# Rotated query and key rows moved in 2 transfers a tile, and narrower waits, in a hybrid attention encoder layer

**Profiler page.** How to read it: one execution, slowest core, us unless ns; L and a number is a source line. 1 busy time by engine, 2 the same in 40 slices (tenths; PEclk the granted TensorE clock), 3 DMA queues, 4 the chain that set the end, 5 groups by cost and what they waited for, 6 DMA issues and landing times.

```text
span 2008.8 us, 33127 instructions; the slowest of 8 cores (2003.6 to 2008.8 us)
## 1 busy us (share of the span) xinstructions
PE 1897.4 (94%) x12002; PEld 1094.7 (54%) x12002; DVE 1000.0 (50%) x1388; ACT 753.3 (37%) x1070; POOL 187.2 (9%) x281
## 2 busy tenths in 40 slices
PE   4999989998889999999999999999999999999996
PEld 1444445554445555556666644666654566644565
DVE  3654221334664544554666631466631366643677
ACT  4622101107877777766222200122210122233565
POOL 5610000000000000001000000000000000001000
PEclk9999999999999999999999999999999999999998
DMA  9762234362004435557444444444444464444613
GB/s 224 223 131 43 44 64 80 55 121 55 29 2 87 82 75 85 88 96 130 74 74 75 76 74 82 75 77 80 73 72 77 82 107 74 68 75 82 114 44 126
DMA packets 64862, 170.57 MB, mean 85 GB/s; under 512 B 11200, under 2 KB 25792, under 8 KB 64576
## 3 DMA queue, kind: packets, MB, share of 16 engines
q0 software_dynamic: 34992, 125.58, 37.8%
q1 hardware_dynamic: 29456, 42.60, 6.9%
q10 hardware_dynamic: 256, 0.26, 0.0%
HBM read 279.29 MB, written 8.39 MB: 143 GB/s over the span
## 4 chain that ended last, share of the span: by engine, by line
PE 82%; DVE 6%; ACT 4%; issue 3%; DMA 2%; SPq 2%; DVEq 0%; POOL 0%; ACTq 0%; POOLq 0%
PE ps L375 82%; ACT big L805 4%; DVE big L1082 3%; DVE big L1094 2%; DMA big<-xo 1%; SPq L1672 1%; DMA big<-big 1%; SPq L1711 1%; DVE big L1085 0%; POOL big L1624 0%; DVE big L1091 0%; ACTq L946 0%; ACT L805 0%; ACTq L944 0%; SPq L1663 0%
## 5 line engine op out<-in xcount | busy, mean ns | idle before, releaser
L375 PE MATMUL ps<-big 128*128 128x342 bf16 (+5 forms) x12002 | 1897.4, 325 | 99.4 <-DVE big L1082 44.7
L375 PEld LDWEIGHTS ps<-big 128*128 128x128 bf16 (+1 forms) x12002 | 1094.7, 98 | 901.4 <-issue 191.4
L805 ACT ACTIVATE big<-big 128x1024 f32<-128x1024 f32 (+9 forms) x574 | 428.1, 765 | 873.7 <-DVE big L1082 682.5
L1082 DVE TENSOR_TENSOR big<-big 128x342 bf16<-128x342 f32 (+8 forms) x470 | 307.6, 676 | 158.6 <-ACT big L805 125.3
L1085 DVE SCALAR_TENSOR_TENSOR big<-big 128x1024 f32<-128x1024 f32 (+1 forms) x228 | 258.3, 1133 | 214.2 <-ACT big L805 204.6
L805 ACT ACTIVATE big<-ps 128x684 bf16<-128x684 f32 (+1 forms) x432 | 293.9, 710 | 170.6 <-PE ps L375 142.9
L1082 DVE TENSOR_TENSOR big<-ps,big 128x1026 f32<-128x1026 f32 (+7 forms) x271 | 214.3, 808 | 253.6 <-PE ps L375 230.5
L1082 DVE TENSOR_TENSOR big<-big,ps 128x342 f32<-128x342 f32 (+1 forms) x96 | 82.8, 865 | 246.2 <-PE ps L375 244.3
L1615 POOL DMA_DIRECT2D big<-wup x88 | 46.5, 528 | 544.1 <-PE ps L375 509.9
L805 ACT ACTIVATE big<-ps,big 128x512 bf16<-128x512 f32 x50 | 34.2, 686 | 139.0 <-PE ps L375 139.0
L1615 POOL DMA_DIRECT2D big<-wo x48 | 25.4, 529 | 478.2 <-PE ps L375 459.3
(11 more groups left out here) (25 smaller groups left out, 54.6 us busy)
## 6 DMA issues: line engine op xcount, KB each, us to landing
big<-wup POOLq DMA_DIRECT2D x88, 512.0 KB, 5.1
big<-wo POOLq DMA_DIRECT2D x48, 512.0 KB, 6.0
big<-wdn POOLq DMA_DIRECT2D x32, 480.0 KB, 4.9
big<-xa SPq DMA_DIRECT2D x24, 512.0 KB, 4.2
big<-xo SPq DMA_DIRECT2D x16, 512.0 KB, 11.0
big<-wg POOLq DMA_DIRECT2D x16, 512.0 KB, 12.9
big<-wdn POOLq DMA_DIRECT2D x16, 448.0 KB, 4.8
y<-big SPq DMA_DIRECT2D x32, 192.0 KB, 1.9
```

The costliest lines, as they stand in the source:

```text
L375: return pe.matmul(out, lhsT=lhsT, rhs=rhs, start=start, stop=stop)
L805: return ac.activation(out=out, in_=in_, func=func, **kw)
L1082: return ve.tensor_tensor(out=out, in0=a, in1=b, op=op)
```

**Starting point.**

| | before |
|---|---|
| median of 3 runs | 2010.71 us (2009.47 to 2011.61) |
| profiled execution: time, span of its slowest core | 2010.31 us, 2008.8 us |
| spans of the 8 cores | 2003.6 to 2008.8 us |
| PE (TensorE matmul) busy | 1897.4 us, 94% |
| DVE (VectorE) busy | 1000.0 us, 50% |
| ACT (ScalarE) busy | 753.3 us, 37% |
| PE waited for DVE line L1082, in total | 44.7 us in 34 waits, the longest 8.4 us |
| PE waited for ACT line L805, in total | 27.6 us in 45 waits |
| PE waited for DVE line L1094, in total | 4.9 us in 17 waits |
| granted TensorE clock, mean over the span | 0.992 of full |

**Reference program.**

```python
# BATCH 4, SEQ 2048, D_MODEL 2048; 8 heads, 2 components of 64 each, value dim 128
a = rms_norm(h, g_mix)
z = a @ w_in                                   # q, k, v, u, v_gmlp
q = q.reshape(B, S, 8, 2, 64); k = k.reshape(B, S, 8, 2, 64)
# rotary on the first 16 of each 64 (rotate-half form, 8 + 8)
rotated = concat([r1 * cos - r2 * sin, r2 * cos + r1 * sin], -1)
s = einsum('bqhcd,bkhcd->bhcqk', q, k) / 8
pr = softmax(s, -1)
att = pr[:, :, 0] - lam * pr[:, :, 1]
attn_out = rms_norm(einsum('bhqk,bkhd->bqhd', att, v), g_subln) * (1 - lambda_init)
h = h + concat([attn_out, spatial_gating(...)], -1) @ w_out
h = h + conv_glu_ffn(rms_norm(h, g_ffn), w_up, conv_w, conv_b, w_down)
gate = sigmoid(rms_norm(h, g_ple) @ w_ple_gate)
return rms_norm(h + (p @ w_ple_up) * gate, g_final)
```

**Change tried.** Tile 0 and tile 1 of keys and queries get another order of rows: component (0 or 1), then rotary dimension, then head. A staging buffer's 64 rows of one component then go to 8 partitions and 8 heads of kT or qT in one DMA; a tile takes 2 DMAs instead of 16. The inverse frequencies are laid out to match. Two waits of TensorE on key tiles of rotated pieces ("rope") become waits on the last read of PSUM ("cos"). In attention, VectorE's copy of the banks 4 and 5 waits for the weighted sums ("o") only, and the wait for the row sums ("sum") stands behind the copy.

```diff
@@ -320,8 +320,10 @@
             a = sum(1 + (i + 1) % 2 for i in range(n))
             return side[a:] if n == 31 else side[a:a + 1 + (n + 1) % 2]
 
-        def rope_pieces(which):
-            return [(64 * (ch % 2) + 48 + 8 * which, ch // 2, ch * 8, 8) for ch in range(16)]
+        def rope_pieces(dst, src, which, c, x0, n):
+
+            d0 = 64 * c + 48 + 8 * which
+            return dst[d0:d0 + 8, :, x0:x0 + n], src[64 * c:64 * c + 64, 0:n]
 
         def rest_pieces(j):
             out = []
@@ -471,7 +473,7 @@
                 for t in range(2):
                     b = 2 * (blk % 3) + t
                     if blk == 3:
-                        pe.wait_ge(*d_x.at(("rope", 0, 1)))
+                        pe.wait_ge(*d_x.at(("cos", 0)))
                     elif b < 4:
                         pe.wait_ge(*a_x.at(("v", vbank_before(32, b))))
                     else:
@@ -493,7 +495,7 @@
                     if t >= 2:
                         pe.wait_ge(*d_g.at(("u", t - 2)))
                     else:
-                        pe.wait_ge(*d_x.at(("rope", 3 - t, 1)))
+                        pe.wait_ge(*d_x.at(("cos", 3 - t)))
                     own_tile((16, 24)[half] + t % 4, t, "u")
                 if half == 1:
                     pe.wait_ge(*d_g.at(("u", 7)))
@@ -900,9 +902,9 @@
 
 
             ac.wait_ge(*d_g.at(("rot", 2, 1)))
-            for n, (d0, hh, s0, m) in enumerate(rope_pieces(1)):
-                ac.dma_start(out=qT[d0:d0 + m, hh, 0:NT], in_=KS[1][s0:s0 + m, 0:NT]).then_inc(
-                    *ks_out[1].mark(("q", 1) if n == 15 else None, 16))
+            for c in range(2):
+                dst, src = rope_pieces(qT, KS[1], 1, c, 0, NT)
+                ac.dma_start(out=dst, in_=src).then_inc(*ks_out[1].mark(("q", 1) if c else None, 16))
 
 
             def row_log(u, c):
@@ -1374,11 +1376,13 @@
                 ts2(RM, ps[:, 7, 0:NB], 1.0 / 128, EPS, ALU.mult, ALU.add).then_inc(*d_n.mark(("rm", u)))
 
             def take_sums(u):
+                ve.wait_ge(*pe_o.at(("o", 16 * u + 15)))
+                if u:
+                    ve.wait_ge(*d_n.at(("sq3", u - 1)))
+                copy(XO, ps[:, 4:6, 0:NB]).then_inc(*d_n.mark(("xo", u)))
                 ve.wait_ge(*pe_o.at(("sum", 2 * u + 1)))
                 if u:
-                    ve.wait_ge(*d_n.at(("sq3", u - 1)))
                     ve.wait_ge(*pe_o.at(("row", u - 1, 1)))
-                copy(XO, ps[:, 4:6, 0:NB]).then_inc(*d_n.mark(("xo", u)))
                 split3(ps[:, 6, 0:NB], 0, ("s3", u))
 
             def project(b, j):
@@ -1672,6 +1676,15 @@
                     sp.dma_start(out=kT[d0:d0 + m, hh, col:col + 512], in_=KB[i][s0:s0 + m, :]).then_inc(
                         *kb_out[i].mark(kb_n[0] if n == len(pieces) - 1 else None, 16))
                 kb_n[0] += 1
+
+            def move_rotated(blk, which):
+                i = kb_n[0] % 6
+                col = (1024 if blk < 2 else 0) + XB[blk][1] * 512
+                sp.wait_ge(*d_x.at(("rope", blk, which)))
+                for c in range(2):
+                    dst, src = rope_pieces(kT, KB[i], which, c, col, 512)
+                    sp.dma_start(out=dst, in_=src).then_inc(*kb_out[i].mark(kb_n[0] if c else None, 16))
+                kb_n[0] += 1
                 if kb_n[0] > 26:
                     kb_out[i].mark("all", 0)
 
@@ -1702,7 +1715,7 @@
             sp.dma_start(out=posi[:, 0:NT], in_=pos_d[1]).then_inc(*pos_in.mark(1, 16))
             for blk in range(4):
                 for which in range(2):
-                    move_keys(rope_pieces(which), blk, ("rope", blk, which))
+                    move_rotated(blk, which)
             sp.wait_ge(*pe_k.at(("k", 1, 1)))
             const("bias", biash, bsb_d)
 
@@ -1712,7 +1725,9 @@
                         *ks_out[s].mark(("q", t) if n == len(pieces) - 1 else None, 16))
 
             sp.wait_ge(*d_g.at(("rot", 2, 0)))
-            move_queries(0, rope_pieces(0), 0)
+            for c in range(2):
+                dst, src = rope_pieces(qT, KS[0], 0, c, 0, NT)
+                sp.dma_start(out=dst, in_=src).then_inc(*ks_out[0].mark(("q", 0) if c else None, 16))
             for t in range(2, 8):
                 sp.wait_ge(*d_g.at(("q", t)))
                 move_queries((2, 0, 1, 2, 0, 1)[t - 2], rest_pieces(t - 2), t)
@@ -1800,7 +1815,7 @@
     lncols = ca(np.stack([cols(sq("gmlp_ln_g")), cols(sq("gmlp_ln_b"))], axis=1))
     gsub = ca(sq("g_subln").reshape(128, 1))
     lamv = rep(np.stack([sq("lambda_q1"), sq("lambda_k1"), sq("lambda_q2"), sq("lambda_k2")]))
-    invf = np.tile((500000.0 ** (-np.arange(0, 16, 2, dtype=np.float32) / 16)).astype(np.float32), 16).reshape(128, 1)
+    invf = np.tile(np.repeat((500000.0 ** (-np.arange(0, 16, 2, dtype=np.float32) / 16)).astype(np.float32), 8), 2).reshape(128, 1)
 
     def ftiles(w):
 
@@ -1811,7 +1826,7 @@
 
         return ca(w.reshape(4, 4, 128, 2, 512).transpose(3, 0, 2, 1, 4).reshape(2, 4, 128, 2048))
 
-    perm = [ch * 64 + i for ch in range(16) for i in range(8)] + [ch * 64 + 8 + i for ch in range(16) for i in range(8)]
+    perm = [64 * (2 * hh + c) + 8 * k + i for k in range(2) for c in range(2) for i in range(8) for hh in range(8)]
     perm += [ch * 64 + 16 + i for ch in range(16) for i in range(48)]
     perm = np.array(perm)
     wq, wk = ftiles(w_in[:, 0:1024][:, perm]), ftiles(w_in[:, 1024:2048][:, perm])
```

**Predicted.** The prediction took TensorE, busy 94% of the span, as the bound, so only its removable idle time counts: keys 6.9 + queries 4.2 + attention 10.4 = 21.5 us, giving 1989.2 us, range 1984 to 2000.

**Outcome.** Faster: a run takes 1.6% less time than it did.

| | before | after |
|---|---|---|
| median | 2010.18 us | 1978.41 us |
| ratio | | 0.9838 (95% interval 0.9819 to 0.9857) |
| span of the profiled slowest core | 2008.8 us | 1976.9 us |
| median span of the 8 cores | 2005.5 us | 1971.9 us |
| PE busy on that core | 1897.4 us | 1886.5 us |

The account below looks back on a forecast made before the run.

Parts of the forecast that it names:

- three places: Keys, queries and attention: idle time of TensorE that the change can take away, 6.9, 4.2 and 10.4 us.
- attention: Hand-over between units: VectorE's copy starts 0.6 us sooner, TensorE's 0.78 us wait shrinks; 0.45 us on 23 units, 10.4 us.
- some of it comes back as waits for the exponentials: Attention units: part of the 0.6 us sooner start is lost to such waits, so 0.45 us a unit is given.
- The keys: End of the keys: of TensorE's 8.43 us idle, 5.5 + 1.4 = 6.9 us go with the narrower wait.
- The queries: Query tiles: 2 issues instead of 16 free the buffer in time; TensorE's 4.16 us loss goes, 4.2 us.
- The fear that would have made it slower: Query buffers: transfer lands at 25 us, not about 5, holding TensorE about 10 us longer; some 2023 us; slower 0.02.

**Why the prediction was right in direction and too small.**

The change made the kernel 32 us faster (2010.2 to 1978.4 us); 21.5 were forecast. **The main cause of the gain is VectorE's early copy in attention:** with it alone the kernel took 1993.8 us (ratio 0.9905 to the kernel before, which took 2012.3 us beside it), and with everything but it 1997.3 (0.9929, 2011.9 beside it).

*Where the time would go was right.* The prediction named three places where TensorE stood idle behind VectorE: the end of the keys, the query tiles, and the hand-over between two units of attention. All three gained, and runs with one part of the change at a time show which part gained what.

*The term that failed is attention: 0.45 us a unit, 10.4 us; measured were 0.82 us a unit, 18.8 us on 23.* That is the step that failed. It was made too small twice. First, the time by which the copy could start sooner was put at 0.6 us, from the end of the loads of the row sums' weights; the copy really starts 0.78 us sooner, 0.24 us behind the first of those loads and 0.17 us before the last has ended (620.41 against 620.58). So the loads didn't mark the end of the weighted sums that the copy waits for. Second, a quarter of it was taken off because "some of it comes back as waits for the exponentials". Nothing came back. The one longer wait for ScalarE that TensorE has in each unit is the same 0.68 us with and without the early copy. ScalarE had room: its own wait for VectorE's result behind the chain went from 0.93 us to 0.42 with the early copy alone. Of the 0.8 us a unit, TensorE's waits make 0.6 (0.15 and 0.77 before, 0.31 after) and its busy time 0.16. That the chain behind the copy has no slack was shown directly: 0.61 us of work put into it lengthened TensorE's wait by 0.63 us and the 23 units by 14.2 us.

*The keys: 6.9 us forecast, 8.5 measured.* The wait shrank by 6.8 us (8.43 to 1.65), as forecast. What was missing is the granted clock: behind the wait TensorE ran at half clock (1.2 GHz) for a while. The first gating tile then took 9.1 us (269.45 to VectorE's step at 278.51) against 7.2 after (263.67 to 270.91), 1.8 us that no wait shows. The narrower wait brings all of this alone; the 2 DMAs a tile alone bring 5.8 us, because TensorE then still waits 2.85 us for a piece to be written that it doesn't need.

*The queries: 4.2 us forecast, 4.9 measured, close by luck: two errors that nearly cancel.* The 4.16 us were read from the slowest core, core 7, where the wait was longest; on six others it was 2.0 to 3.2 us and on core 2 3.8. On core 7 that stretch gained 7.1 us: 4.2 of wait and about 3 of half clock (from TensorE's restart to VectorE's next step 10.1 us instead of 7.0). With fewer issues the buffers are free before they are wanted, and the DMAs alone bring the whole 4.9 us.

*The half clock was left out of the sum altogether, without a reason.* That it costs time of its own is shown by the fillers: matmuls that nobody reads, put into the two waits with every wait kept, made the kernel faster by 0.27% (0.16 to 0.37), and the clock stayed at 1.00. By the spans, where 33.6 us were gained and 21.5 forecast, attention makes 8.4 us of the difference, the keys 1.6, the queries 0.7, the stretch up to the first copy 0.5 and the end 2.2; 1.0 us was lost ahead of the first rotation. The Trainium skill, in "TensorE: Matmul & The Clock Gate", section "HAM oscillation — how this bites in real kernels", says that a TensorE kept waiting between tiles is throttled again and starts the next tile cold; the trace agrees, with 25 matmuls instead of 30 in 4 us of fully busy time behind the keys' wait.

*The fear that would have made it slower*, that a transfer from 64 partitions into 8 lands late (25 us instead of about 5), came true in part and at no cost. By the semaphore updates in the traces, the two transfers of the first rotated query tile had landed 7.1 to 8.4 us behind the first issue (8 cores), and those of the second 11.0 to 12.5 us; 5 to 6 had been taken. VectorE wants the first buffer again 8.5 us behind that issue, so the margin was 0.1 us on core 3, where its wait of 0.84 us is put down to the transfer, and up to 1.4 us elsewhere. The second buffer is wanted some 14.5 us behind its first issue, so 2 us and more were left there.

*What stays open.* Of the 2.2 us gained between the 24th copy and the end, some 1.6 are a short spell at half clock in the gate stage, behind a wait of 2.02 us that every kernel has. In the one profiled execution of each, it stands on all 8 cores before and on 2 after, but on 4 with the early copy alone and on 5 with everything but it. Cores with the spell take 1120.7 us in this stretch and cores without it 1119.1 (early copy), or 1121.3 and 1119.6 (late copy). Nothing of the change acts there, so that the change takes the spell away isn't shown, and part of the 2.2 us can be chance. The other 0.5 us come with the early copy; why isn't shown.

**What to carry to other kernels.**

When a copy only reads what one group of matmuls wrote, let it wait for that group, and put the wait for the next group behind the copy: in a chain that TensorE waits for at every unit, 0.8 us is worth 18 on 23 units. Before discounting such a gain because another engine might be next, look at whether that engine is itself waiting for the first one. For a wait of TensorE of some microseconds add the half clock behind it, read on several cores: compare the matmuls per microsecond before and behind the wait, since busy time hides it.

**What the runs showed of the hardware.**

Whether the clock falls behind a wait isn't settled by the wait's length alone. In the kernel after, cores 7 and 1 have the same wait of 2.02 us in the gate stage; in the 3 us in which TensorE restarts (1822.7) and the 3 us behind them the clock stays at 1.00 on core 7 and is 0.74 and then 0.69 on core 1, with 14 matmuls in place of 21 in the second 3 us (first fence core 7, second core 1):

```profile
1822.00:1825.00 3.00, 2.26 (x9) 1.45 (x10) 1.77 (x4) 0.64 (x1) 2.02 (x4) 1.00 1.05 208
1825.00:1828.00 3.00, 3.00 (x21) 1.81 (x19) 1.09 (x3) 2.81 (x6) 0.00 (x0) 1.00 1.07 209
```

```profile
1822.00:1825.00 3.00, 2.28 (x5) 1.43 (x6) 1.14 (x2) 0.60 (x1) 2.00 (x4) 0.74 1.05 209
1825.00:1828.00 3.00, 3.00 (x14) 1.52 (x14) 1.54 (x3) 2.81 (x6) 0.00 (x0) 0.69 1.07 203
```

With the narrower key waits alone, a wait of 2.88 us in the query tiles left the clock at 1.00 on core 6, and one of 2.18 us on core 2 was followed by a spell at half clock.

The issue of an SBUF-to-SBUF DMA took about the same whether it moved much or little: on ScalarE's queue 16 took 13.11 us (0.82 each, 16 KB) and 2 took 1.88 us (0.94 each, 128 KB). What a tile cost in issues here was set by the number of its DMAs.

A transfer at the start of attention made one core the slowest of the new kernel. ScalarE waits there for the last query piece, 3.37 us on core 2 (1.1 to 1.6 on the cores before), and the clock falls behind it (core 2 after):

```profile
449.72 1.37 ACT L807 ACTIVATE big<-ps 128x684 bf16<-128x684 f32 x2 [3.37 <-DMA big<-big]
...
450.61 7.25 PE L377 MATMUL ps<-big 128*128 128x342 bf16 x40 [3.19 <-ACT big L807]
```

```profile
452.00:455.00 3.00, 3.00 (x23) 1.17 (x22) 0.00 (x0) 0.91 (x2) 0.00 (x0) 0.50 0.02 5
```

Up to its first copy core 2 took 20.2 us where the others took 15.7 to 16.2, which is most of the 5.0 us by which its span is above the median. It isn't a new loss of the 2 DMAs a tile: with the early copy alone, core 4 waited 3.06 us in the same place (18.7 us), and with the narrower key waits alone core 1 waited 3.21 us (19.5 us), both with 16 DMAs a tile.
